# Mixture-of-experts stage: three 32-row visits in four column tiles, and chunk 10's high part made ahead of the second silu

**Profiler page.** The page is one execution under the profiler, slowest core; times in us unless marked ns, Lnnn a source line. Parts: engine busy times, 40 slices in busy tenths (PEclk is TensorE's granted clock), DMA queues, the critical chain, the costliest instruction groups (busy, mean ns, idle before and its releaser), DMA issues.

```text
span 2563.7 us, 33704 instructions
## 1 busy us (share of the span) xinstructions
PE 2450.3 (96%) x11704; PEld 1644.5 (64%) x11704; DVE 1554.8 (61%) x1861; ACT 1052.2 (41%) x1340; POOL 525.1 (20%) x490
## 2 busy tenths in 40 slices
PE   6999998999998949999999999999999999999998
PEld 3775565455556735665675768667667667667775
DVE  1113437667656766776876876446446446449997
ACT  2221223444444224564554554224224223226764
POOL 0000022465666020111211211100100100102111
PEclk9999999999998969999999999999999999999999
DMA  7630022000012366987987987879879879879994
GB/s 288 214 124 1 26 67 96 5 6 7 1 52 95 116 240 204 325 285 256 320 279 258 331 266 278 286 251 347 293 251 340 302 251 330 310 252 386 382 388 176
DMA packets 239980, 556.43 MB, mean 217 GB/s; under 512 B 27585, under 2 KB 31074, under 8 KB 238786
## 3 DMA queue, kind: packets, MB, share of 16 engines
q1 hardware_dynamic: 224144, 508.44, 55.5%
q0 software_dynamic: 12928, 46.67, 6.9%
q10 hardware_dynamic: 2834, 0.36, 0.1%
HBM read 519.66 MB, written 35.75 MB: 217 GB/s over the span
## 4 chain that ended last, share of the span: by engine, by line
PE 57%; issue 2%; ACT 2%; DVE 1%; POOL 0%; ACTq 0%; DVEq 0%; POOLq 0%
PE PS L2143 28%; PE PS L2156 12%; PE PS L2139 8%; PE PS L2152 4%; ACT wh L2275 2%; PE PS L2107 1%; PE PS L2118 1%; PE PS L2130 1%; PE PS L2223 1%; DVE wl L2379 0%; PE PS L2127 0%; DVE hTl L2372 0%; DVE hid L2397 0%; PE PS L2231 0%; PE PS L2234 0%
## 5 line engine op out<-in xcount | busy, mean ns | idle before, releaser
L2379 DVE TENSOR_TENSOR wl<-w,wh 128x2048 fp32r<-128x2048 f32 x312 | 713.6, 2289 | 253.7 <-ACT wh L2275 252.1
L2275 ACT ACTIVATE wh<-w 128x2048 fp32r<-128x2048 f32 x312 | 597.3, 1915 | 356.4 <-PE PS L2143 260.6
L2143 PE MATMUL PS<-wh,xTh 128*128 128x512 f32 x1088 | 352.8, 406 | 0.0
L2143 PE MATMUL PS<-wl,xTh 128*128 128x512 f32 x1088 | 336.2, 390 | 0.0
L2143 PE MATMUL PS<-wh,xTl 128*128 128x512 f32 x1088 | 335.6, 390 | 0.0
L2045 POOL COPY idxg<-tokens 128x1 int32 (+1 forms) x47 | 31.7, 692 | 1080.0 <-PE PS L2107 1041.2
L2143 PEld LDWEIGHTS PS<-wh,xTh 128*128 128x128 f32 x1088 | 200.9, 189 | 63.0 <-issue 21.1
L2143 PEld LDWEIGHTS PS<-wl,xTh 128*128 128x128 f32 x1088 | 204.8, 188 | 43.9
L2143 PEld LDWEIGHTS PS<-wh,xTl 128*128 128x128 f32 x1088 | 204.5, 188 | 43.3
L2139 PE MATMUL PS<-w,xTr 128*64 128x512 f32 x896 | 201.7, 595 | 0.0
L2156 PE MATMUL PS<-wh,hTh 128*128 128x512 f32 x544 | 178.2, 409 | 11.6 <-DVE hTl L2372 11.6
(11 more groups left out here) (403 smaller groups left out, 3346.1 us busy)
## 6 DMA issues: line engine op xcount, KB each, us to landing
w<-in_w_gu_dram SPq DMA_DIRECT2D x544, 512.0 KB, 11.3
w<-in_w_down_dram SPq DMA_DIRECT2D x136, 1024.0 KB, 11.9
later_wmod<-in_w_mod_dram SPq DMA_DIRECT2D x8, 2048.0 KB, 8.1
wmod<-in_w_mod_dram SPq DMA_DIRECT2D x8, 1024.0 KB, 14.4
x<-in_x_dram SPq DMA_DIRECT2D x8, 512.0 KB, 3.6
rowm<-rowm_dram SPq DMA_DIRECT2D x16, 256.0 KB, 3.3
w_out<-in_w_out_dram SPq DMA_DIRECT2D x1, 4096.0 KB, 12.7
ox<-in_x_dram SPq DMA_DIRECT2D x8, 512.0 KB, 4.4
```

The source lines that it names most:

```text
L2143: mm = pe.matmul(PS[:, b[g], :], x[part.n][:, k, :], ws[s][:, kk, g, :], start=False, stop=end and x is xTl)
L2275: act.activation(wh[c % SLOTS][:, :], w[c][:, :], ACT.Copy).then_inc(s_hi, 1)
L2379: dve.tensor_tensor(wl[c % SLOTS][:, :], w[c][:, :], wh[c % SLOTS][:, :].bitcast(F32), ALU.subtract).then_inc(s_lo, 1)
```

**Timings so far.**

- three runs: 2563.61, 2581.07, 2562.51 us
- profiled execution: 2565.79 us, span 2563.7 us
- TensorE, VectorE, ScalarE, GpSimd busy: 2450.3, 1554.8, 1052.2, 525.1 us
- mean granted TensorE clock: 0.979
- a (WIDE, NARROW) pair, 1549.42 to 1644.14 us: 94.72 us
- its WIDE visit, its NARROW visit: 70.48 us, 24.24 us
- a 128-row visit at the end, 2345.37 to 2382.49 us: 37.12 us
- scatter and gather issues on GpSimd: 47 each

**Task.**

```python
def routed_ffn(h, router_w, router_b, w_gu, b_gu, w_down, b_down):
    ...
    logits = (t @ router_w + router_b).astype(jnp.float32)
    top_logit, top_idx = lax.top_k(logits, TOP_K)          # TOP_K = 4, N_EXPERTS = 32, T = 1024
    gates = jax.nn.softmax(top_logit, axis=-1)
    ...
    def expert_block(args):
        xb, e = args
        gu = xb @ w_gu[e] + b_gu[e]                         # D = 1024 -> 2 * 1024
        glu = jnp.minimum(gu[:, :D_FF], SWIGLU_LIMIT)
        lin = jnp.clip(gu[:, D_FF:], -SWIGLU_LIMIT, SWIGLU_LIMIT)
        return (glu * jax.nn.sigmoid(SWIGLU_ALPHA * glu) * (lin + 1)) @ w_down[e] + b_down[e]
    ...
    y = jnp.einsum('tkd,tk->td', y_rows[slot].reshape(T, TOP_K, shp[-1]), gates.astype(h.dtype))
```

**Change tried.** Three of the eight NARROW visits, those of the three ranks with the fewest rows of the 31 that are ranked, become LEAST visits of 32 rows: four column tiles, each of 32 rows and a quarter of the columns. Their second half uses another bank, and the turning of the next rows is put earlier in the visit, around the turning of the second half of the hidden rows. The gate column is copied four times and the result is made in four pieces. In all visits with split chunks ScalarE makes chunk 10's high part ahead of the second silu.

```diff
+N32 = N192 + 3
...
-    narrow = [(64, 3 * p + 2, 2 * p + 1) for p in range(N192, NPAIR)]
-    for r, place in enumerate(wide + mixed + alone + full + narrow + [(192, 0, 0)]):
+    narrow = [(64, 3 * p + 2, 2 * p + 1) for p in range(N32, NPAIR)]
+    least = [(32, 3 * p + 2, 2 * p + 1) for p in range(N192, N32)]
+    for r, place in enumerate(wide + mixed + alone + full + narrow + least + [(192, 0, 0)]):
...
-NARROW = (Part(0, True, (6,), (0,), (4,), 6, 7),)
+NARROW = (Part(0, 2, (6,), (0,), (4,), 6, 7),)
+LEAST = (Part(0, 4, (6,), (5,), (4,), 6, 7),)
...
+        def tile_rows(part, u):
+            n = P // part.tiles
+            return slice(n * u, n * u + n)
...
                     end = c % 4 == 3 and kk == 1
-                    if part.half:
-                        for u in range(2):
-                            mm = pe.matmul(PS[64 * u:64 * u + 64, b[0], :], xTr[part.n][:, k, :], wrv[c][:, kk, :, Q * u:Q * u + Q], start=False, stop=end)
+                    if part.tiles:
+                        n = H // part.tiles
+                        for u in range(part.tiles):
+                            mm = pe.matmul(PS[tile_rows(part, u), b[0], 0:2 * n], xTr[part.n][:, k, 0:P // part.tiles], wrv[c][:, kk, :, n * u:n * u + n],
+                                           start=False, stop=end)
...
-                    if part.half:
-                        for u in range(2):
-                            mm = pe.matmul(PS[64 * u:64 * u + 64, b[0], :], hTr[part.n][:, k, :], wrv[c][:, kk, u, :], start=begin, stop=end)
+                    if part.tiles:
+                        for u in range(part.tiles):
+                            mm = pe.matmul(PS[tile_rows(part, u), b[0], 0:D // part.tiles], hTr[part.n][:, k, 0:P // part.tiles], wdn[c][:, kk, tile_cols(part, u)],
+                                           start=begin, stop=end)
...
+                        if c == 9 and parts is LEAST:
+                            pe.wait_ge(s_xg, rows_in)
+                            turn_rows(following, 0)
                         if c == (9 if raw else 8) and not alone:
                             pe.wait_ge(s_h, 2 * v + 2)
                             turn_hidden(parts, 1)
+                        if c == 9 and parts is LEAST:
+                            turn_rows(following, 1)
+                            continue
...
-                with pe.Fori(N192, NPAIR) as i:
+                with pe.Fori(N192, N32) as i:
+                    visit(2 * i, i + N192, WIDE, FOR_SMALL, 48 * i + 16)
+                    visit(2 * i + 1, None, LEAST, FOR_BIG, 48 * i + 48)
+                with pe.Fori(N32, NPAIR) as i:
...
                     this(9)
+                    this(10)
                     silus(parts, 1, before)
-                    this(10)
                     hidden_kept(1, parts, 4 * v + 4)
```

More of the change, by code:

```diff
@@ L1899, in _ @@
                 chain.done(dve.tensor_copy(m.gates[:, :], PS[:, 2, NBLK:2 * NBLK]))
[L1902 to L1905, removed]
-NARROW = (Part(0, True, (6,), (0,), (4,), 6, 7),)
-SPILL = (Part(0, False, (0, 1), (2, 3), (4, 5), 6, 7),)
+Part = namedtuple("Part", "n tiles first second down lower upper")
+WIDE = (Part(0, 0, (0, 1), (4, 5), (0, 1), 0, 6), Part(1, 0, (2, 3), (6, 7), (2, 3), 1, 7))
+MIXED = (Part(0, 0, (0, 1), (4, 5), (0, 1), 0, 6), Part(1, 2, (2,), (6,), (2,), 1, 7))
+FULL = (Part(0, 0, (6, 7), (0, 1), (4, 5), 6, 7),)
+NARROW = (Part(0, 2, (6,), (0,), (4,), 6, 7),)
+LEAST = (Part(0, 4, (6,), (5,), (4,), 6, 7),)
+SPILL = (Part(0, 0, (0, 1), (2, 3), (4, 5), 6, 7),)
 FOR_BIG, FOR_SMALL, FOR_SPILL = ((0, 1), (2, 3)), ((4,), (5,)), ((6,), (7,))
@@ L1914, in phase_experts @@
     H = FF // 2
-    Q = H // 2
     SLOTS = 3
@@ L1967, in phase_experts @@
         s_r, s_nw, s_rn, s_o = sem("rstd_raw"), sem("rstd_chain"), sem("rstd_ready"), sem("out_ready")
+        wdn = [t.rearrange("p (k n) -> p k n", k=2) for t in w]
         whv, wlv, wrv = ([s.rearrange("p (k g n) -> p k g n", k=2, g=2) for s in ws] for ws in (wh, wl, w))
@@ L1982, in turned, with folded, tile_cols @@
             return PS[:, bank, :].rearrange("p (q n) -> p q n", q=4)
-        def folded(bank):
-            return PS[:, bank, 0:2 * P].rearrange("p (q n) -> p q n", q=4)
+        def folded(bank, tiles):
+            return PS[:, bank, 0:4 * P // tiles].rearrange("p (q n) -> p q n", q=4)
+        def tile_rows(part, u):
+            n = P // part.tiles
+            return slice(n * u, n * u + n)
+        def tile_cols(part, u):
+            n = D // part.tiles
+            return slice(n * u, n * u + n)
         with nc.Block() as block:
@@ L2076, in _ @@
                     small(i, P)
-                with pool.Fori(N192, NPAIR - 1) as i:
+                with pool.Fori(N192, N32) as i:
+                    big(i, P)
+                    small(i, P // 4)
+                with pool.Fori(N32, NPAIR - 1) as i:
                     big(i, P)
@@ L2113, in turn_hidden @@
                         bank = part.upper if half else part.lower
-                        for q in range(2 if part.half else 4):
+                        for q in range(4 // part.tiles if part.tiles else 4):
                             out = PS[:, bank, q * P:(q + 1) * P]
-                            if part.half:
-                                out = PS[:, bank, 0:2 * P].rearrange("p (u q n) -> p q u n", u=2, q=2)[:, q, :, :]
+                            if part.tiles:
+                                out = PS[:, bank, 0:4 * P // part.tiles].rearrange("p (u q n) -> p q u n", u=part.tiles, n=P // part.tiles)[:, q, :, :]
                             ins = pe.transpose(out, hid[part.n][:, q * P:(q + 1) * P], m.ident[:, :])
@@ L2123, in bias @@
                     b = part.second if j else part.first
-                    if part.half:
+                    if part.tiles:
                         both = m.bias3.rearrange("r (g n) -> r g n", g=2)
-                        for u in range(2):
-                            mm = pe.matmul(PS[64 * u:64 * u + 64, b[0], :], sel[:, 0:64], both[:, :, H * j + Q * u:H * j + Q * u + Q], start=True, stop=False)
+                        n = H // part.tiles
+                        for u in range(part.tiles):
+                            mm = pe.matmul(PS[tile_rows(part, u), b[0], 0:2 * n], sel[:, 0:P // part.tiles], both[:, :, H * j + n * u:H * j + n * u + n],
+                                           start=True, stop=False)
                     else:
@@ L2205, in visit @@
                             turn_rows(following, 0)
-                        if c == 10 and following:
+                        if c == 10 and following and parts is not LEAST:
                             turn_rows(following, 1)
@@ L2252, in rows_kept @@
                     act.wait_ge(s_tp, which)
-                    for part in sorted(parts, key=lambda part: not part.half):
+                    for part in sorted(parts, key=lambda part: not part.tiles):
                         p, ks = part.n, slice(4 * half, 4 * half + 4)
-                        if part.half:
+                        if part.tiles:
                             act.activation(xTr[p][:, ks, :], turned(banks[p])[:, :, 0:64], ACT.Copy).then_inc(s_eh, 1)
@@ L2262, in hidden_kept @@
                     act.wait_ge(s_tp, which)
-                    for part in sorted(parts, key=lambda part: not part.half):
+                    for part in sorted(parts, key=lambda part: not part.tiles):
                         p, bank, ks = part.n, part.upper if half else part.lower, slice(4 * half, 4 * half + 4)
-                        if part.half:
-                            act.activation(hTr[p][:, ks, :], folded(bank), ACT.Copy, scale=1.0 / ALPHA).then_inc(s_eh, 1)
+                        if part.tiles:
+                            act.activation(hTr[p][:, ks, :], folded(bank, part.tiles), ACT.Copy, scale=1.0 / ALPHA).then_inc(s_eh, 1)
                         else:
@@ L2284, in silus @@
                     for p, part in enumerate(parts):
-                        n = Q if part.half else H
+                        n = H // part.tiles if part.tiles else H
                         act.wait_ge(s_g, before + (len(parts) * j + p + 1))
@@ L2315, in visit, with narrow @@
                         ahead(2)
-                def narrow(v, before):
-                    silus(NARROW, 0, before)
-                    silus(NARROW, 1, before)
+                def narrow(v, parts, before):
+                    silus(parts, 0, before)
+                    silus(parts, 1, before)
                     split(0, v + 1, None)
-                    rows_kept(0, WIDE, FOR_BIG[0], 4 * v + 5)
+                    rows_kept(0, WIDE, FOR_BIG[0], 4 * v + (4 if parts is LEAST else 5))
                     split(1, v + 1, None)
@@ L2330, in _ @@
                 visit(2 * N192 - 1, FULL, 6 * (N192 - 1) + 4, WIDE, FOR_BIG, True)
-                with act.Fori(N192, NPAIR) as i:
+                with act.Fori(N192, N32) as i:
```

(48 more changed lines are left out.)

**Outcome.** Change in run time: -1.5%.

The changed kernel takes 2530.24 us (median of 4, 2526.13 to 2532.13) against 2564.57 us (median of 4, 2562.51 to 2581.07) of the kernel before. The ratio is 0.985 with an interval of 0.981 to 0.989, so it is faster by 1.1 to 1.9%.

What follows compares the result with a forecast made beforehand. The prediction took TensorE to set the time over the expert stage. From 2563.6 us it subtracted 26 us for the three 32-row visits and 8 us for the moved chunk 10: about 2530 us, 8 times in 10 between 2522 and 2548.

Steps and rivals of the forecast that it cites:

- TensorE as the bound: Expert stage: TensorE is busy in all 24.24 us of a 64-row visit, so its savings shorten the span until another engine waits last.
- The matmuls' gain: Three 32-row visits: 192 records at 0.061 us, 11.7 us instead of 22.0 us, a gain of 10.3 us per visit.
- What the shorter visit loses again: After the second hidden transpose and before the second row group, TensorE waits for VectorE: 1.7 us subtracted per visit.
- the term was 26: Part one, the three 32-row visits: 8.6 us net per visit, times 3, gives 26 us.
- The reordering: One-part visits: chunk 10's high part before the silu starts VectorE's low part some 0.7 us earlier, saving 8 us.
- Rows that don't fit: One or two least used experts hold over 32 rows, 37.1 us each: about 2567 or 2604 us; chance one in six.
- Late chunks: 32-row visits: the next expert's first chunk lands late, as buffers are freed late relative to the visit's end; a smaller loss, unsized.
- the two terms: Three 32-row visits, 26 us, and chunk 10's high part moved ahead in one-part visits, 8 us.

**Why the prediction was right, and where its terms were off.**

**The main cause.** The kernel became 34 us faster (2564.57 to 2530.24 us) mainly because TensorE, which ran without a gap through the expert stage, needs 14.5 us instead of 24.24 us for each of three visits; the periods of these visits and their neighbours shrank by 28.2 us in all. Four column tiles side by side stream 256 columns each where two streamed 512: a record (the trace's entry for one matmul) costs 0.058 us of TensorE instead of 0.225, with twice as many records. Put in alone, the three visits took the kernel to 2538.73 us. With 32 rows in two tiles that still stream 512 columns, the visit stayed at 23.87 us. So it is the tiles and not the smaller number of rows. The Trainium skill, "TensorEngine Tiling (Array Packing)", section Tiling Modes, says that different tiles can load weights and multiply in parallel; the trace agrees: a float32 record of 512 columns on the whole array costs 0.441 us, one in two tiles 0.226 us, and one in four tiles with 256 columns 0.058 us, where a quarter of half of 0.441 is 0.055.

**The second cause.** Chunk 10's high part on ScalarE went ahead of the second silu, into time in which ScalarE waited 2.96 us for a clamp. VectorE's low part of this chunk starts 0.85 us earlier, and TensorE's wait for the hidden rows' low part fell from 11.6 to 1.5 us. With this edit alone the kernel took 2550.72 us and that wait was 1.4 us; with the 32-row visits but the old order it was 11.6 us again.

**TensorE as the bound: right.** The prediction read from the stretch of the 64-row visit that TensorE had no gap in it, so that its savings count in full until another engine's chain is longer. This happened, with a gap of 1.05 us at the end of the shorter visit.

**The matmuls' gain: right mechanism, 0.5 us too small.** It took 0.061 us per record, doubled from a four-tile matmul of 128 columns elsewhere in the kernel, and got 11.7 us per visit. Measured were 11.2 us, a gain of 10.8 us instead of 10.3. A share of a record that doesn't grow with its columns would do this, as it was doubled too; no run separates it.

**What the shorter visit loses again: mis-sized.** The forecast had two waits on VectorE, 0.8 and 0.9 us per visit. The first was 1.05 us: behind the second hidden transpose VectorE needed 3.7 us and TensorE 2.7, not 3.9 and 3.1; the 3.1 rested on no row that the prediction names. The second cost 0.2 us: the term set VectorE's 3.6 us against TensorE's 2.7 us and left out the bias matmuls that open the next visit. VectorE in fact needed 3.4 us and TensorE 3.3. The third visit's pair lost a further 0.9 us to a chunk that landed late. So the three visits gave 28.2 us where the term was 26.

**The reordering: right mechanism, 2 us too small.** It expected 8 of the 11.6 us back, from a low part that starts 0.7 us earlier in 12 visits, and got 10.1: in the visit read, VectorE's whole wait of 0.85 us for ScalarE went away.

**Rows that don't fit: did not happen.** The way to the other side was an expert with over 32 rows among the three least used, at 37.1 us each. The scatter ran 47 times before and after, so none spilled.

**Late chunks: happen, in some runs.** The prediction named as a smaller loss that the next expert's first chunk would land late. Chunk 0 landed in time in the changed kernel, but in its third 32-row visit ScalarE waited 1.47 us for chunk 1, and TensorE 0.86 us behind it. With the next rows turned in the older order, one run had chunk 1 land 3.4 us late, and TensorE waited 3.0 us; a later profile of the same kernel had 0.20 us at the first wait and none at the second. In the traces of the kernels without four-tile visits, ScalarE waited for no chunk in these pairs.

The sum of the terms was 34 us, the medians moved by 34.3 us. This closeness is partly chance: by the traces the two terms are 28.2 and 10.1 us, both larger than forecast, and the two profiled runs lie 39.4 us apart, of which 1.5 us lie ahead of the expert stage.

What stays open: why the two changes made alone gave 40.0 us in medians and 34.3 us together. The intervals of 0.4% cover it, and in the traces the parts add up within 1 us. The profiled run of the changed kernel is its fastest; the other three took 3.4 to 6.0 us longer, and no trace shows where.

**What to carry to other kernels.**

Where the trace shows TensorE without a gap, count its records: an operand with 32 or fewer stationary columns can be cut into four column tiles, and the price is read off any four-tile matmul in the same trace. Then lay the next engine's chain beside the shortened stretch, with the small matmuls counted on TensorE's side, and look whether the next transfers still land in time. On an engine whose order the program fixes, work that doesn't depend on a pending wait belongs in front of it, as long as it ends before what is waited for.

**What the runs showed of the hardware that was not expected.**

The last stage, from the start of the last visit's longest piece to the end, took 70.5 us in the profile of the changed kernel and 87.1 us in that of the kernel with the next rows turned in the older order (that run took 2545 us, the same kernel 2525 us in others). The stage's instructions are the same. Its busy time, changed kernel first:

```profile
2453.80:2524.30 70.50, 60.19 (x219) 39.37 (x217) 54.52 (x44) 35.92 (x49) 13.43 (x41) 0.92 0.58 220
```
```profile
2456.30:2543.40 87.10, 76.80 (x219) 45.30 (x217) 54.51 (x44) 35.98 (x49) 11.50 (x41) 0.72 0.47 178
```

The granted clock, the third column from the end, was 0.92 in the one and 0.72 in the other, and TensorE's busy time 60.19 and 76.80 us. A block of four float32 bias matmul records in this stage takes 1.98 us in the first and 3.78 us in the second, about the ratio of 2.4 to 1.2 GHz. The first 35 us, which belong to the last visit, ran at a granted clock of 1.00 in both. Behind them, without a wait of TensorE, comes a first block of eight such records. It took 3.86 and 4.08 us at a granted clock of 0.95 and 0.90 (3.69 us and 1.00 in the trace of the kernel before, where the clock did not fall), and in both the single matmuls after it ran at 0.63 us. Then they part. In the changed kernel the clock came back:

```profile
2494.69 0.63 PE L2259 MATMUL PS<-yh,oneh 128*128 128x512 f32 x1
2495.11 0.63 PE L2262 MATMUL PS<-yl,oneh 128*128 128x512 f32 x1
2495.54 0.54 PE L2259 MATMUL PS<-yh,oneh 128*128 128x512 f32 x1
2495.92 0.40 PE L2262 MATMUL PS<-yl,oneh 128*128 128x512 f32 x1
2496.25 1.98 PE L2251 MATMUL PS<-bdn,gT 32*128 32x512 f32 x4
```

In the slower one it didn't: from 2495.5 to 2533.4 us, the end of the matmuls, the granted clock was 0.50, the 1.2 GHz level, though TensorE was busy without a gap:

```profile
2527.26 0.63 PE L2256 MATMUL PS<-yl,oneh 128*128 128x512 f32 x1
2527.82 3.78 PE L2245 MATMUL PS<-bdn,gT 32*128 32x512 f32 x4
```

What decides between the two was not found: the kernel with 32 rows in two tiles took some 15 us longer, at a lower mean clock, in half of its ten timed runs, and all three traces with a run time and clock of that kind have this longer stage (87.1, 87.1 and 87.5 us). A change of a few microseconds can be hidden by it, unless the stages ahead are compared by themselves. The Trainium skill, "TensorE: Matmul & The Clock Gate", section Part 1, says that the throttled state is the default and that activity releases it. The changed kernel's trace agrees, with 0.63 us going to 0.40 us amid matmuls. The slower one doesn't: there 37.9 us of matmuls without a gap did not release it, and the measurement decides.

The low clock was also seen, in the same run, right behind the 3.0 us wait on the late chunk. In the stretch that follows, the granted clock is 0.50, and matmuls that otherwise take 0.62 us in pairs take 1.05:

```profile
1628.00:1632.00 4.00, 1.15 (x6) 0.60 (x4) 3.40 (x3) 1.72 (x4) 1.35 (x2) 0.89 1.03 394
1632.00:1638.00 6.00, 5.85 (x14) 4.42 (x15) 4.20 (x6) 1.72 (x1) 3.76 (x3) 0.50 1.05 394
1638.00:1700.00 62.00, 62.00 (x284) 50.66 (x284) 31.60 (x30) 21.30 (x17) 1.96 (x4) 1.00 0.85 314
```

The pair with this wait took 90.71 us where its neighbours took 84.6, 6.1 us more: 3.0 us of this wait, 0.5 us more at the wait before it, and so some 2.7 us, an estimate, in slower matmuls.
